# Broadcasting small factors with four matmuls, and turning the router's blocks in the projection's banks

**Profiler page.** The page is one execution under the profiler, slowest core; times in us unless marked ns, Lnnn a source line. Parts: engine busy times, 40 slices in busy tenths (PEclk is TensorE's granted clock), DMA queues, the critical chain, the costliest instruction groups (busy, mean ns, idle before and its releaser), DMA issues.

```text
span 3173.6 us, 49142 instructions
## 1 busy us (share of the span) xinstructions
PE 2971.5 (94%) x17999; PEld 2599.3 (82%) x17999; DVE 2639.5 (83%) x4941; ACT 901.2 (28%) x1364; POOL 989.2 (31%) x833
## 2 busy tenths in 40 slices
PE   8999999999973783999999999999999999999998
PEld 6766776688873773899999999999999999999997
DVE  3566565379998883899999999999999999999974
ACT  3223332222223772222222222222222322222232
POOL 0000000000000000455555555555555555555510
PEclk9999999999996887999999999999999999999999
DMA  6000015111100767888989999898989988898951
GB/s 230 20 21 25 26 47 179 54 54 39 41 14 1 211 184 258 294 321 319 321 318 321 326 322 340 313 324 320 323 317 331 330 325 317 317 331 311 328 181 68
DMA packets 282895, 692.00 MB, mean 218 GB/s; under 512 B 26664, under 2 KB 111916, under 8 KB 282800
## 3 DMA queue, kind: packets, MB, share of 16 engines
q0 software_dynamic: 112896, 411.09, 37.4%
q1 hardware_dynamic: 151488, 264.21, 23.2%
q10 hardware_dynamic: 18416, 15.73, 1.5%
HBM read 632.23 MB, written 58.72 MB: 218 GB/s over the span
## 4 chain that ended last, share of the span: by engine, by line
PE 60%; DVE 5%; DMA 2%; issue 2%; DVEq 0%; ACT 0%; SPq 0%; ACTq 0%
PE pj L1423 28%; PE ob L1442 27%; PE tr L1413 3%; PE gb L1209 2%; DVE second L1190 2%; DVE first L1186 1%; DMA gate_scratch<-whole 1%; DMA raw<-in_peer_down 1%; DVE xg L1594 1%; DVE fine L1168 0%; DVE xo L1623 0%; DVE coarse L1172 0%; DVE xo L1715 0%; DVE dt_lo L1599 0%; DVE s_lo L1614 0%
## 5 line engine op out<-in xcount | busy, mean ns | idle before, releaser
L1388 POOL DMA_INDIRECT ring<-in_peer_down,rows x384 | 475.4, 1238 | 840.5 <-issue 445.1
L1388 POOL DMA_INDIRECT ring<-in_peer_up,rows x384 | 478.4, 1246 | 350.1 <-DVE xg L1594 162.0
L1594 DVE SCALAR_TENSOR_TENSOR xg<-ring,weight,xg 128x1024 f32<-128x1024 f32 x384 | 493.2, 1284 | 20.9 <-DVE xg L1594 0.9
L1442 PE MATMUL ob<-up_hi,s_hi 128*128 128x512 f32 x1280 | 499.7, 390 | 0.9 <-DVE xo L1623 0.7
L1442 PE MATMUL ob<-up_lo,s_hi 128*128 128x512 f32 x1280 | 499.2, 390 | 0.0
L1442 PE MATMUL ob<-up_hi,s_lo 128*128 128x512 f32 x1280 | 498.1, 389 | 0.0
L1423 PE MATMUL pj<-xt_hi,dt_hi 128*128 128x320 f32 x2048 | 478.1, 314 | 0.0
L1423 PE MATMUL pj<-xt_hi,dt_lo 128*128 128x320 f32 x2048 | 467.0, 309 | 0.0
L1423 PE MATMUL pj<-xt_lo,dt_hi 128*128 128x320 f32 x2048 | 466.8, 309 | 0.0
L1587 DVE SCALAR_TENSOR_TENSOR ring<-ring,xng 128x1024 f32<-128x1024 f32 x384 | 454.0, 1216 | 0.0
L1623 DVE TENSOR_TENSOR xo<-ob,xo 128x1024 f32<-128x1024 f32 x320 | 388.5, 1217 | 31.1 <-PE ob L1442 30.6
(11 more groups left out here) (270 smaller groups left out, 3849.5 us busy)
## 6 DMA issues: line engine op xcount, KB each, us to landing
raw<-in_peer_down SPq DMA_DIRECT2D x129, 512.0 KB, 9.4
upr<-in_peer_up SPq DMA_DIRECT2D x128, 512.0 KB, 7.6
gw<-gate_scratch SPq DMA_DIRECT2D x128, 320.0 KB, 6.1
gate_scratch<-whole SPq DMA_DIRECT2D x4, 8192.0 KB, 28.0
weights<-in_w_in SPq DMA_DIRECT2D x7, 2048.0 KB, 15.1
weights<-in_peer_wq SPq DMA_DIRECT2D x4, 2048.0 KB, 7.9
gate_scratch<-whole ACTq DMA_DIRECT2D x1, 8192.0 KB, 34.8
ring<-in_peer_down,rows POOLq DMA_INDIRECT x384, 6.8
```

What stands on the lines that cost most here:

```text
L1388: nc.gpsimd.indirect_dma_start(buf[:, :], None, table, bass.IndirectOffsetOnAxis(ap=index, axis=0)).then_inc(arrived, 16)
L1442: last = mm(OB[(par + tb) % 2][:, d], a[turn][j][:, tok], u[turn][j][:, d], start=(n == 0), stop=(n == 5))
L1594: V.scalar_tensor_tensor(xg[:, :], slot, weight[:, k:k + 1], xg[:, :], ALU.mult, ALU.add).then_inc(read.sem, 1)
```

**Old kernel.**

- time, median of 3: 3174.64 us (3173.72 to 3175.32)
- profiled execution, own time: 3175.32 us
- its span in the trace: 3173.6 us
- TensorE (PE) busy: 2971.5 us, 94%
- VectorE (DVE) busy: 2639.5 us, 83%
- ScalarE (ACT) busy: 901.2 us, 28%
- GpSimd (POOL) busy: 989.2 us, 31%

**Computes.**

```python
def mlstm(q, k, v, i_pre, log_f):          # chunks of 64, 4 heads
    ...
    def step(carry, inp):
        c_mem, n_mem, m = carry
        q_c, k_c, v_c, logw_c, a_c, m_in_c = inp
        m_new = jnp.maximum(a_c + m, m_in_c)
        decay = jnp.exp(a_c + m - m_new)
        w = jnp.exp(logw_c - m_new[..., None])
        c_mem = decay[..., None, None] * c_mem + jnp.einsum('bhs,bhsk,bhsv->bhkv', w, k_c, v_c)
        n_mem = decay[..., None] * n_mem + jnp.einsum('bhs,bhsk->bhk', w, k_c)
        num = jnp.einsum('bhlk,bhkv->bhlv', q_c, c_mem)
        den = jnp.maximum(jnp.abs(jnp.einsum('bhlk,bhk->bhl', q_c, n_mem)),
                          jnp.exp(-m_new)[..., None])
        return (c_mem, n_mem, m_new), num / den[..., None]
...
def peer(xn, wq, keys, down, up):
    q = (xt @ wq).reshape(t, PEER_HEADS, 2, PEER_DKEY // 2).astype(jnp.float32)
    sub = jnp.einsum('thpd,hpnd->thpn', q, keys.astype(jnp.float32))
    s_top, i_top = lax.top_k(sub, PEER_TOPK)
    cand = (s_top[:, :, 0, :, None] + s_top[:, :, 1, None, :]).reshape(t, PEER_HEADS, PEER_TOPK * PEER_TOPK)
    best, flat = lax.top_k(cand, PEER_TOPK)
    ...
    y = jnp.concatenate([y_ret, y_m], axis=-1).astype(x.dtype) @ w_out
    x = x + y
    x = x + peer(rms_norm(x, norm2_g), peer_wq, peer_keys, peer_down, peer_up)
```

**Change tried.** In the mixing stage the diagonal on GpSimd and its matmul with ones are gone; four matmuls, one for each head, multiply `cat` by a table that selects the head, each into 4 columns of `sm_bc`. In the router the transposes of every block go to banks 0 and 1, which the output projection also fills. So the projection and the queries both stand behind ScalarE's copies of the transposes (`xT_copied`), and a block's transposes stand behind the copies of the previous block's four score banks (`sub_copied`), a wait that stood ahead of the queries. The wait for the copied pairs (`pair_copied`) ahead of the transposes is gone.

```diff
--- before.py
+++ after.py
@@ -130,8 +130,6 @@
         gates = sb("gates", [H, 7, P])
         small = sb("small", [H, 24])
         cat = sb("cat", [H, 4])
-        spread = sb("spread", [H, H, 4])
-        ones = sb("ones", [H, P])
         wtok = wv[:, :, :, P]
         bc = sb("bc", [P, H, 4])
 
@@ -159,7 +157,7 @@
         three = NM[:, 0:(H - 1) * (P + 1)].rearrange("p (h d) -> p h d", d=P + 1)
 
         names = ("ss_done eps_done xs_done xT_ready hT_done gates_ready gsb_done mx_ready mx_copied conv_done "
-                 "conv_exp cT_done gateT_ready gate_read gate_abs gate_log gate_diff gate_exp spread_done w_ready w_copied "
+                 "conv_exp cT_done gateT_ready gate_read gate_abs gate_log gate_diff gate_exp w_ready w_copied "
                  "rq_ready q_parts qr_done rk_ready k_parts kr_done rv_ready v_copied mv_ready v1_copied "
                  "qT_ready qT_copied kT_ready kT_copied scores_ready scd_done rg_ready rg_exp srg_done "
                  "mo_ready mo_exp smo_done wv_done o_ready o_copied s_ready s_done mq_ready mqT_copied "
@@ -252,7 +250,6 @@
             nc.gpsimd.memset(S[:, :, :], 0.0).then_inc(zeroed, 1)
             nc.gpsimd.memset(C[:, :, :], 0.0).then_inc(zeroed, 1)
             nc.gpsimd.memset(m_seq[:, :], 0.0).then_inc(zeroed, 1)
-            nc.gpsimd.memset(ones[:, :], 1.0).then_inc(zeroed, 1)
 
             def rotate(b):
 
@@ -267,18 +264,9 @@
                 pool.dma_start(y_dram[bass.ds(b, 1), :, :].rearrange("a p n -> p (a n)"),
                                yT[:, :, :].rearrange("p h t -> p (h t)")).then_inc(y_stored, 16)
 
-            def diagonal(b):
-                pool.wait_ge(loaded["tables"], 16 * TABLES)
-                pool.wait_ge(e["gate_exp"], b + 1)
-                nc.gpsimd.tensor_tensor(spread[:, :, :], select[:, :, 0:4],
-                                        cat[:, :].unsqueeze(1).broadcast_to([H, H, 4]), ALU.mult).then_inc(
-                                            e["spread_done"], 1)
-
             rotate(0)
-            diagonal(0)
             with pool.Fori(1, NB) as b:
                 rotate(b)
-                diagonal(b)
                 store(b - 1)
             store(NB - 1)
             pool.wait_ge(y_stored, 16 * NB)
@@ -540,7 +528,7 @@
                 dve.wait_ge(e["rstd_done"], b)
                 V.tensor_tensor(G[:, :, :], G[:, :, :], heads(stats[:, 0, :]), ALU.mult).then_inc(e["g_done"], 1)
 
-            dve.wait_ge(zeroed, 5)
+            dve.wait_ge(zeroed, 4)
             eps(0)
             dve.wait_ge(loaded["small"], 16 * SMALL)
             body(0, tail=False)
@@ -656,9 +644,9 @@
                         pe.wait_ge(e["hm_done"], b)
                     pe.wait_ge(e["gate_exp"], b + 1)
                     tp(sm_w, gates[:, 2, :], ident[0:H, 0:H])
-                    pe.wait_ge(e["spread_done"], b + 1)
-                    mm(sm_bc, ones[:, :], spread[:, :, :].rearrange("p h c -> p (h c)"), start=True,
-                       stop=True).then_inc(e["w_ready"], 1)
+                    for h in range(H):
+                        last = mm(sm_bc[:, 4 * h:4 * h + 4], select[:, h, :], cat[:, :], start=True, stop=True)
+                    last.then_inc(e["w_ready"], 1)
                     by_channel(b, P1, "rg", RG, "v_copied")
                 if not front:
                     first_outputs(range(0, 12))
@@ -776,7 +764,6 @@
         bit = digit_f[:, :, :].bitcast(U32)
         banks = out_banks + [ctx.enter_context(nc.psum_tensor(f"pb{i}", [P, 512], F32)) for i in range(2, 8)]
         out_of = lambda b: banks[6:8] if isinstance(b, int) and b == 1 else banks[0:2]
-        turned = lambda b: banks[0:2] if isinstance(b, int) and b == 0 else banks[6:8]
         hv = lambda t: t[:, :].rearrange("p (h d) -> p h d", d=P)
 
         ld = {n: sem("r_ld_" + n) for n in ("x", "y", "xn", "x1")}
@@ -840,8 +827,8 @@
             def front(b, dense, more=True, pairs_of=None):
 
                 act.wait_ge(e["xT_ready"], b + 1)
-                nc.scalar.copy(x2T[:, 0:4, :], hv(turned(b)[0]))
-                nc.scalar.copy(x2T[:, 4:8, :], hv(turned(b)[1])).then_inc(e["xT_copied"], 1)
+                nc.scalar.copy(x2T[:, 0:4, :], hv(banks[0]))
+                nc.scalar.copy(x2T[:, 4:8, :], hv(banks[1])).then_inc(e["xT_copied"], 1)
                 if dense:
                     act.wait_ge(e["xT_copied"], b + 1)
                     nc.scalar.copy(xt_hi[:, :, bass.ds((b - gathered) * P, P)], x2T[:, :, :]).then_inc(e["xT_hi"], 1)
@@ -901,20 +888,16 @@
                                   start=(k == 0), stop=(k == KC - 1))
                 last.then_inc(e["out_ready"], 1)
 
-            def front(b, more=True, pairs_of=None, pairs_before=0):
-
-                first = isinstance(b, int) and b == 0
+            def front(b, more=True, pairs_of=None):
+
+
                 pe.wait_ge(e["xh_done"], b + 1)
-                if not (isinstance(pairs_before, int) and pairs_before == 0):
-                    pe.wait_ge(e["pair_copied"], pairs_before + 1)
                 for k in range(KC):
-                    last = tp(hv(turned(b)[k // 4])[:, k % 4, :], xh[:, k * P:(k + 1) * P], ident[:, :])
+                    last = tp(hv(banks[k // 4])[:, k % 4, :], xh[:, k * P:(k + 1) * P], ident[:, :])
                 last.then_inc(e["xT_ready"], 1)
-                if more and not first:
+                pe.wait_ge(e["xT_copied"], b + 1)
+                if more and not (isinstance(b, int) and b == 0):
                     project(b + 1)
-                pe.wait_ge(e["xT_copied"], b + 1)
-                if not first:
-                    pe.wait_ge(e["sub_copied"], 4 * b)
                 for j in range(J):
                     for k in range(KC):
                         last = mm(hv(banks[2 + j // 4])[:, j % 4, :], wq[:, k, j * P:(j + 1) * P], x2T[:, k, :],
@@ -944,11 +927,16 @@
             project(1)
             pe.wait_ge(e["keysT_done"], 4)
             front(0)
-            with pe.Fori(0, gathered + 1) as b:
+            with pe.Fori(0, gathered) as b:
+                pe.wait_ge(e["sub_copied"], 4 * b + 4)
                 front(b + 1)
+            pe.wait_ge(e["sub_copied"], 4 * gathered + 4)
+            front(gathered + 1)
             with pe.Fori(gathered + 1, NB - 2) as b:
-                front(b + 1, pairs_of=b - 1, pairs_before=b - 1 - gathered)
-            front(NB - 1, more=False, pairs_of=NB - 3, pairs_before=NB - 3 - gathered)
+                pe.wait_ge(e["sub_copied"], 4 * b + 4)
+                front(b + 1, pairs_of=b - 1)
+            pe.wait_ge(e["sub_copied"], 4 * (NB - 2) + 4)
+            front(NB - 1, more=False, pairs_of=NB - 3)
             pairs(NB - 2)
             pairs(NB - 1)
```

**Outcome.** The kernel now needs 1.0% more time.

| | before | changed |
|---|---|---|
| time, median of 4 | 3174.98 us (3173.72 to 3177.53) | 3208.68 us (3204.42 to 3210.51) |
| ratio | | 1.0103, 95% interval 1.0086 to 1.0120 |
| profiled execution, own time | 3175.32 us | 3207.2 us |
| its span | 3173.6 us | 3205.5 us |
| PE busy | 2971.5 us | 2991.8 us |

The kernel became slower by 33.7 us, where about 19 us were forecast, and 24 us at most.

A forecast was written before the change was run, and what follows sets the result against it. The prediction took TensorE to bound the mixing groups and the router. It added 5 us for narrow matmuls and 14.6 us for router waits, 19.6 us, to reach 3194.2 us, between 3188 and 3199, with chance 0.97 slower.

The forecast's parts named there:

- the narrow matmuls: Mixing stage: four matmuls of eight records replace one of two, 0.6 to 0.7 us more per block, 5 us over 8 blocks.
- TensorE bounds the router: Router: TensorE runs without a gap and VectorE waits for ScalarE in 6 of 8 blocks, so nearly all stalls reach the end.
- The rival of the prediction: Router: VectorE sets the pace, stalls vanish in its slack, narrow matmuls cost nothing, about 3175 us; chance of same time 0.02.
- the last block's own first wait: Router, last block: its wait for the score copies is hidden, as VectorE is the later engine in its last two blocks.
- two waits of 1.25 and 1.24 us: Router, blocks 1 to 6: waits ahead of transposes and of projection, 6 x 2.5 = 15 us less 0.4.
- The first price: Router: transposes wait for the copies of all four score banks, 1.25 us per block, about 0.85 for the first block.
- The second: Router: the projection waits until ScalarE has emptied both banks, priced by the last block's idle time of 1.24 us.
- The step that failed: Whole sum: it held only 5 us for matmuls and 14.6 us for router waits, with no term for a lower clock.
- nothing behind gives the loss back: Stages behind the router: they follow in series, so they give back none of the 19.6 us.

**Why the direction was right and the size was not.**

The kernel became slower by 33.7 us (3174.98 to 3208.68 us, ratio 1.0103), where 19 us were forecast. The main cause is the router: its part of the change alone made the kernel 25.5 us slower. TensorE sets the pace there (before the change it was busy for 311.8 of the 313 us from 617 to 930 us), and the change opened two gaps in its work per block. In the profile of the changed kernel the router lost 24.9 us up to its last scores: 18.3 us by the waits themselves and 6.6 us by stretches at half clock behind the pairs of gaps.

- **The forecast that the narrow matmuls cost 0.6 to 0.7 us per block, 5 us in all: right in size.** Eight records of 4 columns took 0.96 us from start to start where the two of before took 0.30 us, so 0.66 us per block and 5.3 us for the eight blocks. A record with 4 columns cost TensorE as much as one with 129 (0.12 us each against 0.13 us by 1.03 us for eight of the readout), so here the count of matmuls mattered and not their width. Taking the product off GpSimd gained nothing: it was ready 4.1 us (first block) and 5.3 us (last block) before TensorE came to it (GpSimd's product of the last block started at 508.5 us and took 0.2 us, TensorE's matmul started at 514.01 us). The mixing part alone made the kernel 7.4 us slower, which is more than 5.3 us: a half-clock stretch at the end of that stage adds to it.
- **The forecast that TensorE bounds the router, so that its stalls reach the end: right.** VectorE's wait for ScalarE, which stands behind the query banks, grew from 20.2 to 44.0 us. The rival of the prediction, that VectorE's slack would hide the stalls, fell with that. As forecast, the last block's own first wait was hidden, since VectorE is the later engine there: 35.6 us of delay at TensorE's last scores became 34.3 us at the last transposes of the pairs but one.
- **The forecast of two waits of 1.25 and 1.24 us, 2.5 us per block, 14.6 us: the right waits, priced too low.** TensorE's idle time was 1.22 and 1.25 us. But what counts is the time from one start to the next: scores to transposes went from 3.57 to 4.96 us (1.39 us more), transposes to projection from 0.87 to 2.33 us (1.46 us more). The first price left out the 0.13 us from the end of ScalarE's copies to the start of the transposes (729.28 to 729.41 us). The second took the idle time alone, and the transposes, which cost 0.87 us when the projection follows at once, end only 1.09 us after their start. So a block paid 2.85 us, and the waits cost 18.3 us up to the last scores, of which 1.3 us were hidden.
- **The step that failed: every group of matmuls was priced at its length of before.** The prediction moved work and added waits, and took the clock as given. In the changed kernel four of the six projections ran up to 1.7 us longer (15.3 to 15.5 instead of 13.8 us from start to start), 6.6 us in all, and the work from the end of the mixing stage to the router's first scores 4.9 us longer. These 11.5 us are most of what the forecast missed: the spans of the two profiles differ by 31.9 us, 12.3 us more than the 19.6 us of the forecast's sum. The waits' 3.7 us and the mixing stage's 0.8 us come on top, and 3.7 us were hidden or given back. The granted clock was 0.91 and 0.76 of full speed on average over the stretches that hold this work, with 0.50 near the start of each, and 1.00 in the stretch before each.
- **That the gaps bring the router's low clock is shown by filling them.** With six unused matmuls in each of the two gaps, at the same waits and in the same order, every projection took 14.0 us and the kernel 3200.43 us, 25.3 us over before instead of 33.7 us. With only the gap ahead of the projection filled it took 3199.01 us, with the same short projections. With only that gap opened in the kernel before (the transposes in shared banks, the wait for the scores left in its place) it took 3184.94 us, 9.0 us over before, and no projection was slow. So neither the banks, nor the place in the span (with both gaps filled the third projection started 0.3 us from where it was slow in the changed kernel), nor either gap alone is the cause: it takes both. But both are not always enough. In the changed kernel two of the six pairs ahead of a projection left the clock full. So did the pair ahead of the last block's queries (1.14 and 1.16 us), there and in the kernel with the router part alone. What decides between them, and whether the 8 transposes between the two gaps matter, was not tried.
- **What stays open** is the stretch from the end of the mixing stage to the router's first scores, 4.9 us in the changed kernel. 3.9 us of it lie in the mixing stage, where the half clock starts behind the second of three waits of 1.80, 1.31 and 1.22 us that the kernel before has too. All four profiles with the narrow matmuls show it and none of the three without them. Whether it comes from the matmuls or from the 5.2 to 6.5 us by which that stretch lies later was not tried. The other 1.0 us lies at the start of the router, behind an idle time of 4.9 us that both kernels have; there the kernel before has a shorter stretch at a low clock too (0.61 from 566 to 570 us).
- **The forecast that nothing behind gives the loss back: missed by 2.4 us.** The delay of 35.6 us at TensorE's last scores was 31.9 us at the end. 1.3 us were hidden in VectorE's tail of the router, as said, and 2.4 us came back in the two stages behind. There TensorE's waits for the DMA that brings the expert weights (`raw`) were 44.6 us in all instead of 46.4 us, which is 1.8 us of it; why was not tried.

The Trainium skill, in "TensorE: Matmul & The Clock Gate", section "A second HAM failure mode: psum-queue depth-cycling", tells of a bf16 kernel in which TensorE idles briefly between groups of matmuls, cycling through its PSUM banks, and the clock goes back and forth between 1.2 and 2.4 GHz. This case agrees: the projection behind two short gaps took 15.69 us, and 14.00 us with one of them filled.

**What to carry to other kernels.**

Where TensorE sets the pace, a new wait in its program costs more than the idle time that it shows. First, it also costs the overlap between the two groups, so read start to start (1.46 us here for 1.25 us of idle time); then, where a second short gap stands near (here 8 transposes away), it may cost a stretch at half clock in the work behind them, so give the sum a term for that and look in the profile for waits of the same kind and what the granted clock did there. Giving two results the same bank gained nothing here and turned two sets of copies out of the banks into waits of the engine that fills them; and one matmul with 16 columns was cheaper than four with 4 (0.30 against 0.96 us), even though another engine had to prepare its operand, since that engine was early.

**What was not expected of the hardware.**

Two gaps of 1.22 and 1.25 us, 8 transposes apart, were enough to bring the clock to 1.2 GHz for part of the next 15 us, while one gap of 1.31 us alone was not in any of five blocks, nor one of 1.25 us in a sixth. It does not happen every time: four projections of six were slow in the profile of the changed kernel, and all six in that of its router part alone, with the same gaps, and in neither were the last block's queries slow behind such a pair. And work that nobody needs made the kernel faster: the 84 extra matmuls in the gaps took 8 us off its time, and the 42 in the second gap alone 10 us.
